# Fixing three experts of the second mixture layer ahead of the routing, loading their weights in the norm, and moving the overflow loop behind them

**Trace summary.** The page is one execution under the profiler, slowest core; times in us unless marked ns, Lnnn a source line. Parts: engine busy times, 40 slices in busy tenths (PEclk is TensorE's granted clock), DMA queues, the critical chain, the costliest instruction groups (busy, mean ns, idle before and its releaser), DMA issues. The chain is left out here.

```text
span 2858.2 us, 47463 instructions
## 1 busy us (share of the span) xinstructions
PE 2191.6 (77%) x20052; PEld 1310.5 (46%) x20052; DVE 1052.4 (37%) x1844; ACT 730.3 (26%) x1780; POOL 115.2 (4%) x133
## 2 busy tenths in 40 slices
PE   4978788669989988889998639992996466674780
PEld 2944265523333433333333227892664256563670
DVE  2235554432222222222222152226665764443114
ACT  3223455201011100101011012124665314321231
POOL 0000000000000000000000020000000211000001
PEclk8989889869999999999999769996997688785995
DMA  5356601168999999999999762110000000304973
GB/s 204 104 203 252 255 1 67 61 284 325 421 422 418 421 421 422 422 420 422 421 421 417 303 229 91 60 32 5 1 1 1 1 1 8 125 15 163 418 308 119
DMA packets 145336, 620.73 MB, mean 217 GB/s; under 512 B 33188, under 2 KB 63908, under 8 KB 91880
## 3 DMA queue, kind: packets, MB, share of 16 engines
q1 hardware_dynamic: 117048, 572.35, 49.5%
q0 software_dynamic: 8064, 29.36, 2.8%
q10 hardware_dynamic: 20016, 16.02, 1.8%
HBM read 584.37 MB, written 33.32 MB: 216 GB/s over the span
## 5 line engine op out<-in xcount | busy, mean ns | idle before, releaser
L2023 PE MATMUL psum<-w,x 128*32 128x512 f32 x5184 | 625.6, 631 | 124.7 <-DMA w<-in_w_mlp 103.0
L2023 PEld LDWEIGHTS psum<-w,x 128*32 128x32 f32 x5184 | 164.2, 114 | 525.7 <-issue 357.8
L731 PE MATMUL psum<-high 128*128 128x512 f32 (+3 forms) x832 | 292.7, 352 | 36.9 <-DVE low L753 36.9
L2179 DVE TENSOR_TENSOR u<-psum,x 128x512 f32<-128x512 f32 x81 | 56.0, 692 | 708.5 <-PE psum L2023 708.5
L2032 PE MATMUL psum<-w,act_turned 128*32 128x256 f32 x5184 | 299.3, 384 | 3.8 <-DVE act_turned L2188 3.5
L731 PE MATMUL psum<-high,low 128*128 128x512 f32 (+3 forms) x832 | 291.6, 351 | 0.0
L731 PE MATMUL psum<-low,high 128*128 128x512 f32 (+3 forms) x832 | 291.6, 351 | 0.0
L2032 PEld LDWEIGHTS psum<-w,act_turned 128*32 128x32 f32 x5184 | 168.0, 112 | 164.4 <-issue 66.2
L753 DVE TENSOR_TENSOR low<-weight_slots,high 128x1024 fp32r<-128x1024 f32 (+3 forms) x84 | 89.3, 1067 | 291.6 <-ACT high L747 291.3
L731 PEld LDWEIGHTS psum<-high 128*128 128x128 f32 x832 | 159.8, 192 | 58.3 <-ACT high L747 37.8
L731 PEld LDWEIGHTS psum<-low,high 128*128 128x128 f32 x832 | 159.8, 192 | 20.2
(11 more groups left out here) (460 smaller groups left out, 2730.1 us busy)
## 6 DMA issues: line engine op xcount, KB each, us to landing
w<-in_w_mlp SPq DMA_DIRECT2D x192, 2048.0 KB, 28.7
weight_slots<-in_w_ada SPq DMA_DIRECT2D x12, 2048.0 KB, 10.9
weight_slots<-in_w_mod SPq DMA_DIRECT2D x12, 2048.0 KB, 11.2
weight_slots<-in_w_in SPq DMA_DIRECT2D x9, 2048.0 KB, 8.4
gu<-in_w_gate SPq DMA_DIRECT2D x16, 1024.0 KB, 16.9
gu<-in_w_up SPq DMA_DIRECT2D x16, 1024.0 KB, 19.7
down<-in_w_down SPq DMA_DIRECT2D x16, 1024.0 KB, 18.6
weight_slots<-in_w_out SPq DMA_DIRECT2D x6, 2048.0 KB, 11.0
```

The source lines that it names most:

```text
L731: mm = pe.matmul(psum[:, p.group % 8, 0:p.width], *p.operands(x, weights[:, n % 2], u * QK_ + kc, kc), start=p.first and u == 0 and kc == ...
L2023: mm = pe.matmul(psum[g * RB:(g + 1) * RB, bank, :], b.turned[:, kc, q * RB:(q + 1) * RB], w[:, i, g * BANK:(g + 1) * BANK], start=kc == 0 ...
L2179: step.reach(dve.tensor_tensor(b.u[:], psum[:, bank, :], b.bias[:], ALU.add), s.biased, at + 1)
```

**Old kernel.**

| quantity | value |
|---|---|
| median of 3 runs | 2861.81 us (2859.31 to 2868.58) |
| profiled execution | 2859.98 us |
| its span in the trace | 2858.2 us |
| TensorE matmul busy | 2191.6 us (77%), 20052 instructions |
| VectorE / ScalarE busy | 1052.4 us (37%) / 730.3 us (26%) |
| mean granted TensorE clock | 0.872 |
| weight loads of the second experts | 48 of 1024 KB, median 16.9 to 19.7 us from issue to landing |

**Task.**

```python
def hier_moe(h, p):
    b, L, d = h.shape                                   # L = 512, d = 1024
    t = h.reshape(-1, d)
    g_prob = jax.nn.softmax((t @ p['w_rg'] + p['b_rg']).astype(F32), axis=-1)
    g_val, g_idx = lax.top_k(g_prob, 1)                 # best of 4 groups
    e_logits = (t @ p['w_re'] + p['b_re']).astype(F32).reshape(-1, MOE_GROUPS, EXPERTS_PER_GROUP)
    e_sel = jnp.take_along_axis(e_logits, g_idx[:, :, None], axis=1)[:, 0]
    e_val, e_idx = lax.top_k(jax.nn.softmax(e_sel, axis=-1), TOP_K_IN_GROUP)   # two of its 4 experts
    ...
    gate = jnp.einsum('td,edf->tef', t, p['w_gate'])    # 16 experts, f = 256
    up = jnp.einsum('td,edf->tef', t, p['w_up'])
    hid = jax.nn.silu(gate) * up * combine[..., None]
    return jnp.einsum('tef,efd->td', hid, p['w_down']).reshape(b, L, d)

# in second_block
        x = layer_norm(alpha * x + g_a * latent_mixer(hx, ctx_side, p, cos, sin), ln1_g[l], ln1_b[l])
        x = layer_norm(alpha * x + g_f * hier_moe(x * (1.0 + sc_f) + sh_f, p), ln2_g[l], ln2_b[l])
```

**Patch.** Experts 0, 1 and 2 get a fixed place: the placing stage gives them negative keys, so that they are always ranks 13, 14 and 15, and each has 3 blocks. The other 13 experts are ranked as before, with a cap list that is changed so that the sum stays 40 blocks. `in_turn` puts the fixed ranks first. Their weights no longer depend on the routing: experts 0 and 1 are requested in `ln1`, expert 2 in the transposing stage, and the weight buffers and the semaphores of their landings now live across the stages. In the experts' stage the 9 fixed blocks come first, then the overflow loop (with buffers, PSUM banks and semaphores of its own, its weights in slot 3 requested first of all), then the other 31 blocks, whose weights are requested after the loop's. The rows of a tile are copied out of PSUM by VectorE in place of ScalarE: the first two tiles, and the first after the loop, at once, the others in three parts between the blocks of the tile before. The first mixture layer is not touched. Of the diff below, unchanged helpers and removed lines of the old order are left out.

```diff
@@ -58,7 +58,8 @@
-BY_RANK2 = [6, 6, 4, 3, 3] + [2] * 8 + [1, 1, 0]
+FIXED2 = 3
+BY_RANK2 = [6, 6, 3, 3] + [2] * 5 + [1, 1, 1, 0] + [3] * FIXED2
...
@@ -81,10 +82,11 @@
-    n = sum(x > 0 for x in by_rank)
-    ranks = [x for i in range((n + 1) // 2) for x in dict.fromkeys((i, n - 1 - i))]
+def in_turn(by_rank, fixed=0):
+    n = sum(x > 0 for x in by_rank) - fixed
+    ranks = list(range(len(by_rank) - fixed, len(by_rank)))
+    ranks += [x for i in range((n + 1) // 2) for x in dict.fromkeys((i, n - 1 - i))]
     starts, at = [0] * len(by_rank), 0
     for rank in ranks:
         starts[rank] = at
...
@@ -1679,6 +1681,9 @@
             step(dve.tensor_copy(b.count[:], ps_count[0:E, 0:1]))
             step(dve.scalar_tensor_tensor(out=b.key[:], in0=b.count[:], scalar=float(E), in1=b.ids[0:E, 0:1], op0=ALU.mult,
                                           op1=ALU.add))
+            if fixed:
+                step(dve.tensor_scalar(b.key[0:fixed], b.ids[0:fixed, 0:1], -1.0, -1.0, ALU.mult, ALU.add))
             dve.tensor_scalar(b.keys[:], k.ident[0:E, 0:E], b.key[:, 0:1], None, ALU.mult).then_inc(s.keyed, 1)
             dve.wait_ge(s.counted, 2)
             step.later(dve.tensor_copy(b.pos[:], ps_pos[:, 0:TX * E].rearrange("p (t e) -> p t e", t=TX)))
...
@@ -2216,7 +2221,33 @@
+HELD = 6
+def load_gu(engine, args, b, e, slot, landed):
+    for a, w in enumerate((args.w_gate_2, args.w_up_2)):
+        engine.dma_start(b.gu[:, slot, a].rearrange("p (k n) -> p k n", k=DC),
+                         w[0][ds(e, 1)].rearrange("a (p k) n -> p (a k) n", k=DC)).then_inc(landed, 16)
+def load_down(engine, args, b, e, slot, landed):
+    fk = FF2 // P
+    engine.dma_start(b.down[:, slot].rearrange("p (k n) -> p k n", k=fk),
+                     args.w_down_2[0][ds(e, 1)].rearrange("a (p k) n -> p (a k) n", k=fk)).then_inc(landed, 16)
+def load_fixed(k, args, w, which):
+    def go(engine):
+        for e in which:
+            load_gu(engine, args, w, e, e, k.gu_landed[e])
+            load_down(engine, args, w, e, e, k.down_landed[e])
+    return go
...
+    n_fixed = last_of[FIXED2 - 1] + 1
+    tiles_fixed = (n_fixed + Q - 1) // Q
+    assert tiles * Q == n and turns > HELD > FIXED2 + 1
+    place = lambda turn: turn if turn < FIXED2 else turn + 1
+    turn_at = {place(turn): turn for turn in range(turns)}
+    slot = lambda turn: place(turn) % HELD
+    landings = lambda turn: place(turn) // HELD + 1 - (slot(turn) == FIXED2 and place(turn) > FIXED2)
+    segments = [range(0, n_fixed), range(n_fixed, n)]
+    order = [[("first", part[0])] + [x for b in part for x in ([("first", b + 1)] if b + 1 in part else []) + [("second", b)]]
+             for part in segments]
+    done = {at: i + 1 for i, at in enumerate(order[0] + order[1])}
...
         def _(sync):
+            more, passes = loop(sync)
+            with passes as i:
+                e = sync.value_load(r.blocks[0:1, ds(i, 1)], min_val=0, max_val=E2 - 1)
+                sync.wait_ge(s.first_l, i + 1)
+                sync.sem_inc(s.taken, 1)
+                load_gu(sync, args, b, e, FIXED2, s.landed_l)
+                sync.wait_ge(s.second_l, i + 1)
+                sync.sem_inc(s.taken, 1)
+                load_down(sync, args, b, e, FIXED2, s.landed_l)
+            for turn in range(FIXED2, turns):
                 e = sync.value_load(r.order[0:1, ranks[turn]:ranks[turn] + 1], min_val=0, max_val=E2 - 1)
+                there = place(turn) - HELD
+                if there == FIXED2:
+                    sync.wait_ge(s.second_l, more + 1)
+                    sync.sem_inc(s.taken, 1)
+                elif there >= 0:
+                    sync.wait_ge(s.used, done["first", last_of[turn_at[there]]])
+                load_gu(sync, args, b, e, slot(turn), k.gu_landed[slot(turn)])
+                if there >= 0 and there != FIXED2:
+                    sync.wait_ge(s.used, done["second", last_of[turn_at[there]]])
+                load_down(sync, args, b, e, slot(turn), k.down_landed[slot(turn)])
...
         def _(pe):
...
+            pe.sem_inc(s.turned_l, 1)
+            pe.sem_inc(s.first_l, 1)
+            pe.sem_inc(s.second_l, 1)
+            for t in range(min(2, tiles_fixed)):
+                turn_tile(t)
+            run(0, tiles_fixed)
+            pe.wait_ge(s.activated, n_fixed)
+            pe.wait_ge(s.y_kept, n_fixed)
+            more, passes = loop(pe)
+            with passes as i:
+                pe.wait_ge(s.gathered_l, i * 16 + 16)
+                pe.wait_ge(s.kept_l, i + 1)
                 pe.sem_inc(s.taken, 1)
+                turn_rows(b.rows_l[:], 0).then_inc(s.turned_l, 1)
+                pe.wait_ge(s.kept_l, i + 2)
+                pe.wait_ge(s.landed_l, i * 48 + 48)
+                pe.wait_ge(s.activated_l, i + 1)
                 pe.sem_inc(s.taken, 1)
+                first_product(FIXED2, b.turned_l, 2).then_inc(s.first_l, 1)
+                pe.wait_ge(s.act_ready_l, i + 2)
+                pe.wait_ge(s.y_kept_l, i + 1)
                 pe.sem_inc(s.taken, 1)
+                second_product(FIXED2, b.act_turned_l, 3).then_inc(s.second_l, 1)
+            pe.wait_ge(s.y_kept_l, more + 1)
+            pe.sem_inc(s.taken, 1)
+            for t in range(tiles_fixed, min(n_fixed // Q + 2, tiles)):
+                turn_tile(t)
+            run(1, tiles)
...
         def _(act):
...
+            def run(part):
+                silu(part[0])
+                for at in part:
+                    if at + 1 in part:
+                        silu(at + 1)
+                    keep_y(at)
+            act.sem_inc(s.kept_l, 1)
+            act.sem_inc(s.y_kept_l, 1)
+            act.sem_inc(s.stored_l, 1)
             act.dma_start(b.mods[:], k.rows2[0:1, 3 * D:5 * D].rearrange("o (a p k) -> (o p) a k", a=2, k=DC))\
                 .then_inc(s.mods_loaded, 16)
             act.wait_ge(s.scaled, 1)
-            keep_rows(0)
-            keep_rows(1)
-            silu(0)
-            for at in range(n):
-                if at + 1 < n:
-                    silu(at + 1)
-                keep_y(at)
-                if at % Q == Q - 1 and at // Q + 2 < tiles:
-                    keep_rows(at // Q + 2)
-            more = over_count(act)
-            with act.Fori(0, more) as i:
-                act.wait_ge(s.x_turned, i + (tiles + 1))
-
-                act.wait_ge(s.slots_free, i * 2 + 2)
+            run(segments[0])
+            more, passes = loop(act)
+            with passes as i:
+                act.wait_ge(s.turned_l, i + 2)
...
         def _(dve):
+            shares = [range(0, 3), range(3, 6), range(6, DC)]
+            def keep_rows(t, share):
+                if share[0] == 0:
+                    dve.wait_ge(s.x_turned, t + 1)
+                    if t >= 2:
+                        dve.wait_ge(s.used, done["first", (t - 1) * Q - 1])
+                for m in share:
+                    ins = dve.tensor_scalar(b.turned[:, t % 2, m, :],
+                                            psum[:, 4 + 2 * (t % 2) + m // 4, (m % 4) * P:(m % 4 + 1) * P],
+                                            b.scale[:, m:m + 1], b.mods[:, 0, m:m + 1], ALU.mult, ALU.add)
+                if share[-1] == DC - 1:
+                    ins.then_inc(s.x_kept, 1)
+            def run(part, kept, last_tile):
+                for at in part:
+                    dve.wait_ge(s.silued, at + 1)
+                    if at:
+                        dve.wait_ge(s.act_ready, at)
+                    dve.tensor_tensor(b.act[:], b.sil[:, at % 2], psum[:, at % 2, FW:2 * FW], ALU.mult)\
+                        .then_inc(s.activated, 1)
+                    dve.wait_ge(s.activated, at + 1)
+                    if at >= 2:
+                        dve.wait_ge(s.used, done["second", at - 2])
+                    dve.transpose(b.act_turned[:, at % 2], b.act[:].rearrange("p (j k) -> p k j", k=fk))\
+                        .then_inc(s.act_ready, 1)
+                    t, q = at // Q + 1, at % Q
+                    if kept <= t < last_tile and q < len(shares):
+                        keep_rows(t, shares[q])
+            dve.sem_inc(s.activated_l, 1)
+            dve.sem_inc(s.act_ready_l, 1)
             dve.wait_ge(s.mods_loaded, 16)
             dve.tensor_scalar(b.scale[:], b.mods[:, 1], 1.0, None, ALU.add).then_inc(s.scaled, 1)
+            dve.wait_ge(s.scaled, 1)
+            kept = min(2, tiles_fixed)
+            for t in range(kept):
+                keep_rows(t, range(DC))
+            run(segments[0], kept, tiles_fixed)
+            more, passes = loop(dve)
+            with passes as i:
+                dve.wait_ge(s.silued_l, i + 1)
+                dve.wait_ge(s.act_ready_l, i + 1)
                 dve.sem_inc(s.taken, 1)
+                dve.tensor_tensor(b.act_l[:], b.sil_l[:], psum[:, 2, FW:2 * FW], ALU.mult).then_inc(s.activated_l, 1)
+                dve.wait_ge(s.activated_l, i + 2)
+                dve.wait_ge(s.second_l, i + 1)
```

(106 more changed lines are left out.)

86 lines of the change are left out of this document (26 added, 60 removed).

**Outcome.** New time over old: 0.9974, so close to no change.

The changed kernel takes 2857.16 us (median of 7 runs, 2852.43 to 2859.45) against 2862.32 us (median of 7, 2859.31 to 2868.58): ratio 0.9974, 95% interval 0.9963 to 0.9985. That is 7.4 us less (4.3 to 10.6), where 27 us had been forecast. The runtime count of the overflow loop was one pass, as before: the traces have one gather, one pair of products and one copy of y in it.

A forecast was written before the change was run, and what follows sets the result against it. With 9.4 MB out of the DMA-bound stretch, TensorE becomes the limit: nine blocks to 2660 us, loop to 2677, 31 blocks and seven tiles to 2770, waits to 2772 against 2799; 27 us less, 2835 us (2823 to 2853, 8 in 10).

The forecast's parts named there:

- In the experts' stage the DMA engines set the pace before: Experts' stage, 2645 to 2765 us: DMA moves about 400 GB/s at share 1.0, TensorE busy 14.4 of 20 us.
- 2.61 us for a block and 1.7 for a turned tile, for all 40 blocks: Experts' stage: TensorE's price without waits; 31 blocks take 81 us and seven tiles 12 us, ending near 2770.
- The loop in the middle: Overflow loop after nine blocks: estimated 17 us, to 2677, against 13.4 us for the pass behind the last block.
- perhaps: Loop in the middle: a possibly fallen clock, named within the estimated 17 us.
- the loop's idle time is filled with transfers: Experts' stage: transfers run during the loop, and the limit moves to TensorE; no size of its own.
- VectorE in parts: Turned tiles: 2.6 us each, mostly ScalarE's 2.9 us of keeping rows; VectorE should leave about 1.7 us.
- The start: Experts' stage: first rows no earlier, near 2631 us; blocks start some 4 us after, fixed weights in place.
- One pass of the loop: Overflow loop: one pass likeliest, two or three possible; four passes, three more of 15 us each, would give 2880 us.
- no cost of the early loads in the norm: Norm `ln1`: its loads, together with the extra key instruction, cost under 1 us.
- the stages behind the experts keep their length: Behind the experts' stage: the combination and the norm after it keep their length.

**Why the prediction was wrong.**

The prediction was 27 us less, to 2835 us (2823 to 2853). Measured were 7.4 us less by the ratio, and 2857.16 us, outside the range.

**The main cause.** While the DMA engines are full, TensorE does not get its instructions in time, and the forecast reckoned its pace after the change from a quiet stretch. Instructions come by DMA too: the profile's list of DMA queues has one for them, with 158 pieces and 2.59 MB. With the loads of the twelve experts behind the loop cut to an eighth, all else in place, the experts' stage took 155.7 us in place of 174.8, the kernel 2833.12 us in place of 2857.16, and the gaps of TensorE in which it waits for nothing that the profile shows fell from 21.5 to 5.2 us, 3.1 of them at the loop's entry. From the stage's start to its last copy of y the forecast had 153 us (41 for nine blocks, 17 for the loop, 93 for 31 blocks, 2 of waits) and 170.1 were measured; the gaps outside the loop are 18.6 us. With the small loads the same way took 150.9 us (42.7, 19.1 and 89.1), so the sum is about right for a chip whose DMA engines are not full, and wrong for this kernel.

**The step that failed first: "In the experts' stage the DMA engines set the pace before".** The forecast took a DMA share of 1.0 and TensorE's 14.4 of 20 us as proof that TensorE waited for transfers, and that it would run at its quiet pace once it was the limit. They are no proof: TensorE has no wait for weights in that stretch, while SyncE waited 77.7 us for TensorE to free slots. The forecast's own rows also have TensorE at 17.66 of 20 us from 2745 to 2765 us, at a DMA share of 0.98. TensorE was the limit already, slowed by its gaps. With the three fixed experts' weights put back into the stage, the stage took 9.6 us more, not the 23 us that 9.4 MB take at 416 GB/s. 3.2 us of it come from the start, where the first gather was slower, and 4.1 from gaps; 2.3 are open. So taking 9.4 MB out of the stage is worth 9.6 us in the traces, 6.9 by the ratios.

**The step that failed next: 2.61 us for a block and 1.7 for a turned tile, for all 40 blocks.** The block's price is right in a quiet stretch: in the quiet end of the changed kernel a tile takes 11.7 us, which is 2.61 for each block and 1.3 for the turning. For the nine fixed blocks the forecast had 41 us from the stage's start to the ninth copy, and 48.9 were measured, with four gaps of 6.2 us in sum. For the other 31 blocks it had 93 us against 102.9, with nine gaps of 12.4 us in sum. Without the gaps the nine blocks came out 1.7 us worse than forecast and the 31 blocks 2.5 us better.

**The loop in the middle.** Forecast 17 us, measured 18.3, so this estimate was near. It started from 13.4 us for the pass at the end, counted from the copy of the last block but one; from the last block's copy (2786.73) it is 12.2. In the middle the pass itself is hardly dearer: from the ninth block's copy to the loop's it takes 12.8 us. The other 5.5 us are behind it, where TensorE has to turn the next tile and start its blocks anew: the tenth block's copy comes 8.15 us after the loop's, a block's 2.61 otherwise. Part of this is the clock, which the forecast had named with a "perhaps": granted at 0.50 from 2675 to 2684 us and at 0.77 up to 2690, with a second product of 1.93 us in place of 1.05 and a turning of 1.95 in place of 1.16. That the loop's idle time is filled with transfers was true for the most part (DMA share 0.94 from 2670 to 2680 us, 0.66 from 2680 to 2690) and worth little, since TensorE waited for no weights. With the loop put back behind all blocks the stage took 176.8 us and the kernel 2852.03 us, so the move is neither clearly gain nor loss.

**VectorE in parts.** The forecast took 2.6 us for a turned tile, most of it ScalarE's copying of the rows, and some 0.9 us less for each tile with VectorE. (The stretch that it read as three blocks, 2764.67 to 2772.52 us, holds two; the 2.6 us fit two.) TensorE's timeline of the kernel before shows what the 2.6 us were:

```profile
2764.57 0.82 PE L2315 MATMUL psum<-ident,rows 128*128 128x128 f32 x5
2766.60 0.50 PE L2315 MATMUL psum<-ident,rows 128*128 128x128 f32 x3 [1.21 <-issue]
2767.03 1.95 PE L2328 MATMUL psum<-gu,turned 128*32 128x128 f32 x64
```

TensorE's own turning is 1.3 us and a gap of "issue" 1.2; its next product does not wait for ScalarE's copying. Accordingly, with the rows kept by ScalarE again the stage took 2.6 us more, the kernel 1.1 us more by the ratios, with intervals of some 3 us each way: a gain from VectorE is not shown by the times, and in sum it is little.

**The start.** The forecast had the first rows no earlier, near 2631 us, and the blocks 4 us behind them, so a first copy of y some 18.7 us after the stage's start. The row it went by is the start of ScalarE's copying; the rows themselves were there at 2628.74. They came 4.7 us earlier after the change, 5.1 us after the stage's start, and still the first copy came at 19.5 us, only 2.2 us earlier than before: the products start only behind the second tile's turning, whose rows TensorE waits for until 2632.03, and the table for SiLU is loaded only once the first product is done (1.28 us at 2636.78). That the start came out near the forecast is two errors that nearly cancel.

**What held.** One pass of the loop; no cost of the early loads in the norm; the stages behind the experts keep their length (55.2 us before, 55.3 after, from the request of `gate` to the end).

**Where the gain is.** Of the stage's 9.3 us, 2.2 are at the start and 13.8 in the stream of the 40 blocks, 7.2 of these in fewer and shorter gaps; 6.1 go back to the loop in the middle and 0.6 to the end. The early loads carry it: with the weights of the fixed experts requested in the stage the kernel took 2864.04 us, ratio 0.9998 to before.

**What to carry to other kernels.**

A full DMA share beside a partly idle TensorE doesn't say that TensorE waits for data: look in its waits for the name of a transfer, and for gaps that name nothing and lie in the midst of a product. A price read from a stretch with idle DMA engines must not be carried into one where they are full, if TensorE runs many small instructions (160 in 2.61 us here). There, bytes moved out of the stretch help; fewer and larger matmuls might, which was not tried. Before a wait of one engine is put down to another's work, as the 2.6 us of a turned tile to ScalarE, look at what the waiting engine's own timeline has there.

**What the runs showed of the hardware.**

Instructions are fetched in blocks. The profile page of the changed kernel has, in its list of queues (packets, MB, share of 16 engines):

```profile
q8 instruction: 158, 2.59, 0.4%
```

2.59 MB in 158 pieces is 16.4 KB each. TensorE has 20052 matmuls and as many weight loads in the span, which is 254 for each piece, so this is its queue; and the distance between two gaps is 252 matmuls and weight loads, which leaves out the few waits among them. The Trainium skill, "Runtime: NRT & Kernel Launch", section "Instruction fetch mechanics", says that each engine's sequencer refills its instruction memory by its own DMA queue in blocks of 16 KiB, 256 instructions; the trace agrees, with 16.4 KB and 252 counted instructions. The same section says that the cost of crossing a block is mostly hidden. In the quiet stretches here that holds (no gap after 2767 us), in the full ones it doesn't: from 2640 to 2790 us there are 26 pieces and, outside the loop, 13 gaps of 0.55 to 2.40 us, while with light traffic 27 pieces in 155 us leave three gaps of 0.49 to 0.99 us. The same section says that a taken branch to code outside the fetched window costs a fetch. The gap at the loop's entry (2.90 us in the changed kernel, 3.84 with the rows kept by ScalarE, 4.01 with the fixed weights requested in the stage, 3.14 with small loads) would fit, but TensorE also reads the number of passes there, and no run separates the two.

A gather is quicker when it has a head start on the weight loads. Before, the first weight load is requested 0.16 us behind the first gather, and TensorE gets the rows 9.15 us after the gather's request:

```profile
2619.59 1.02 POOL L2294 DMA_INDIRECT rows<-token_rows,slot_token  x1 [17.50 <-DMA x<-x_rows]
2619.75 0.36 SPq L2256 DMA_DIRECT2D gu<-in_w_gate  x1
...
2628.74 1.97 PE L2315 MATMUL psum<-ident,rows 128*128 128x128 f32 x8 [10.56 <-DMA rows<-token_rows,slot_token]
```

After the change SyncE's first request comes 1.02 us behind it, as the loop stands ahead of it in SyncE's program, and the rows are there after 4.6 us:

```profile
2620.97 1.01 POOL L2332 DMA_INDIRECT rows<-token_rows,slot_token  x1 [17.50 <-DMA x<-x_rows]
2621.99 0.36 SPq L2230 DMA_DIRECT2D gu<-in_w_gate  x1
...
2625.57 1.97 PE L2357 MATMUL psum<-ident,rows 128*128 128x128 f32 x8 [6.01 <-DMA rows<-token_rows,slot_token]
```

With the loop behind all blocks the load is 0.15 us behind the gather and the rows take 9.1 us again; with the fixed experts' weights requested in the stage it is 0.57 us ahead and they take 10.0. With the small loads and with the rows kept by ScalarE it is 1.02 us behind, and they take 4.5 and 4.6. The second gather has no head start in the changed kernel (2622.28, 0.29 us behind the first load), and TensorE gets its rows 9.75 us later. The order alone was not changed in a kernel of its own, so this is read from the traces and not isolated.
